# A two-layer decoder trunk: the four weight combinations of each seven-product chunk formed in place on VectorE instead of partly on GpSimd, with the VectorE and ScalarE queues reordered

## What was changed

All four combinations are made by VectorE in place in the raw weights: a21 <- a21+a22, a21 <- a21-a11, a11 <- a12-a21, a21 <- a22-a21. These are the four values of before (a22-((a21+a22)-a11) is a11-a21), up to rounding. `wsum` and GpSimd's `weight_sum` are gone; GpSimd's eight `keep_normalized` of a layer now stand one behind the other. VectorE's queue has the next chunk's combinations between its `lo7` calls, and `low_h` moves ahead of them. In ScalarE's queue `high_h` and `keep` move forward and `silu_sums` is cut in two, with `hi7(n, 4)` between the halves.

```diff
-        wsum = nc.alloc_sbuf_tensor_at("wsum", [P, 4, P], F32, offset=split_at + 4 * (SLOT + 1536))
...
-            return (a11, wsum[:], a11, wsum[:], a21, a12, a22)[b]
+            return (a11, a21, a21, a11, a21, a12, a22)[b]
...
@@ GpSimd @@
-            def weight_sum(n, part):
...
-                weight_sum(n0[2], 0)
-                weight_sum(n0[2], 1)
                 token_sum(r, 0)
...
                 for t in range(KD):
-                    for part in range(2):
-                        weight_sum(n0[3 + t], part)
                     keep_normalized(t)
-                for n in n1:
-                    for part in range(2):
-                        weight_sum(n, part)
...
@@ ScalarE, hi7 @@
-                if b in (1, 4):
-                    act.wait_ge(wsum_ready, 2 * i + (1 if b == 1 else 2))
-                if b in (2, 3):
-                    act.wait_ge(wdiff_ready, 2 * i + b - 1)
+                if b == 1:
+                    act.wait_ge(wdiff_ready, 4 * i + 1)
+                if 2 <= b <= 4:
+                    act.wait_ge(wdiff_ready, 4 * i + b)
...
@@ ScalarE, ffn @@
                     for c in range(first, s.n):
-                        copy_product(s, c, k, 0)
                         if c > 0:
                             hi7(ch[c], 6)
+                            high_h(s, c - 1, k - 1)
+                        copy_product(s, c, k, 0)
                         if n is not None:
                             hi7(n, 0)
                         copy_product(s, c, k, 1)
                         if n is not None:
                             hi7(n, 1)
                         copy_product(s, c, k, 2)
-                        if c > 0:
-                            high_h(s, c - 1, k - 1)
+                        if hf == 0:
+                            keep(2 * l, c - 3)
                         if n is not None:
-                            for b in range(2, 6):
-                                hi7(n, b)
+                            hi7(n, 2)
+                            hi7(n, 3)
                         else:
                             hi(f0)
-                        if hf == 0:
-                            keep(2 * l, c - 3)
-                        silu_sums(s, c)
+                        silu_first(s, c)
+                        if n is not None:
+                            hi7(n, 4)
+                        silu_second(s, c)
+                        if n is not None:
+                            hi7(n, 5)
...
@@ VectorE, in lo7 @@
-                if b < 2:
-                    a11, a12 = seven_source(c, 0), seven_source(c, 5)
-                    dve.wait_ge(wsum_ready, 2 * seven_index[c] + 2)
-                    if b == 0:
-                        ins = v.tensor_tensor(a11, wsum[:], a11, ALU.subtract)
-                    else:
-                        ins = v.tensor_tensor(wsum[:], a12, a11, ALU.subtract)
-                    ins.then_inc(wdiff_ready, 1)
-                    settled(dve, wdiff_ready)
+            def combine(c, j):
+
+                a11, a12, a21, a22 = (seven_source(c, b) for b in (0, 5, 4, 6))
+                if j == -1:
+                    dve.wait_ge(raw_loaded[c % NRAW], 32 * (c // NRAW + 1))
+                    ins = v.tensor_tensor(a21, a21, a22, ALU.add)
+                elif j == 0:
+                    ins = v.tensor_tensor(a21, a21, a11, ALU.subtract)
+                elif j == 1:
+                    ins = v.tensor_tensor(a11, a12, a21, ALU.subtract)
+                else:
+                    ins = v.tensor_tensor(a21, a22, a21, ALU.subtract)
+                ins.then_inc(wdiff_ready, 1)
+                settled(dve, wdiff_ready)
...
@@ VectorE, ffn, one chunk @@
                         if c > 0:
                             gated_second(s, c - 1)
                             lo7(ch[c], 5)
                             lo7(ch[c], 6)
+                            low_h(s, c - 1, k - 1)
                         if n is not None:
+                            combine(n, -1)
                             lo7(n, 0)
                             lo7(n, 1)
+                            combine(n, 0)
+                            combine(n, 1)
                         add12(s, c)
-                        if c > 0:
-                            low_h(s, c - 1, k - 1)
+                        if n is not None:
+                            lo7(n, 2)
                         add22(s, c)
                         if n is not None:
-                            lo7(n, 2)
+                            combine(n, 2)
+                            lo7(n, 3)
                         else:
                             lo(f0)
-                        if n is not None:
-                            lo7(n, 3)
                         gated_first(s, c)
                         if n is not None:
                             lo7(n, 4)
@@ VectorE, last two chunks of fo @@
                             for b in range(4 * (c - s.n + 2), 7 if c == s.n - 1 else 4):
+                                if b == 0:
+                                    combine(s.c0 + s.n, -1)
                                 lo7(s.c0 + s.n, b)
+                                if b == 1:
+                                    combine(s.c0 + s.n, 0)
+                                    combine(s.c0 + s.n, 1)
+                                if b == 2:
+                                    combine(s.c0 + s.n, 2)
```

More of the change, by code:

```diff
@@ L458, in trunk @@
         hi_done, lo_done = sem("hi_done"), sem("lo_done")
-        seven_hi, seven_lo, wsum_ready = sem("seven_hi"), sem("seven_lo"), sem("weight_sums_ready")
+        seven_hi, seven_lo = sem("seven_hi"), sem("seven_lo")
         product_filled, copied, u3_used, pre_ready = sem("product_filled"), sem("product_copied"), sem("u3_used"), sem("pre_ready")
-        wdiff_ready = sem("weight_differences_ready")
+        wdiff_ready = sem("weight_combination_ready")
         silu_ready = sem("silu_of_sums")
@@ L949, in ln_center @@
                     settled(pool, d_ready)
-            def weight_sum(n, part):
[L953 to L961, removed]
-                else:
-                    ins = pool.tensor_tensor(a21, a11, a21, ALU.subtract)
-                ins.then_inc(wsum_ready, 1)
-                settled(pool, wsum_ready)
             def gn_samples(r, hf):
@@ L992, in ffn_sums @@
             def ffn_sums(r):
-                n0, n1 = st[f"fi{r // 2}0"].chunks, st[f"fi{r // 2}1"].chunks
                 if r == 2:
@@ L1523, in copy_product, with silu_first @@
                 settled(act, copied)
-            def silu_sums(s, c):
+            def silu_first(s, c):
                 i = seven_index[s.chunks[c]]
-                g = s.g0 + 2 * c
                 sil = ff_buffers(s, c)[0]
@@ L1532, in silu_sums, with silu_second @@
                 settled(act, silu_ready)
+            def silu_second(s, c):
+                g = s.g0 + 2 * c
+                sil = ff_buffers(s, c)[0]
                 wait_filled(act, g)
@@ L1568, in ffn @@
                         hi7(ch[3], 5)
-                        silu_sums(s, 2)
+                        silu_first(s, 2)
+                        silu_second(s, 2)
                         first = 3
@@ L2596, in ffn @@
                         if l == 0:
+                            combine(ch[2], -1)
                             lo7(ch[2], 0)
@@ L2599, in ffn @@
                         if l == 1:
+                            combine(ch[2], -1)
                             lo7(ch[2], 0)
                         lo7(ch[2], 1)
+                        combine(ch[2], 0)
+                        combine(ch[2], 1)
                         token_low(l, 0)
@@ L2606, in ffn @@
                         lo7(ch[2], 2)
+                        combine(ch[2], 2)
                         low_h(s, 1, k0 + 1)
@@ L2615, in ffn @@
                         add22(s, 2)
+                        combine(ch[3], -1)
                         lo7(ch[3], 0)
                         lo7(ch[3], 1)
+                        combine(ch[3], 0)
+                        combine(ch[3], 1)
                         lo7(ch[3], 2)
+                        combine(ch[3], 2)
                         lo7(ch[3], 3)
```

## The computation

```python
D_MODEL, SEQ, DEC_BATCH, DEPTH = 1024, 512, 8, 2
D_FF = 2816
# u = x*(1+scale(c)) + shift(c);  x <- LayerNorm(ALPHA*x + (1+gate(c))*ffn(u))
def ffn(u, li):
    gate, up = jnp.split(u @ w_ffn_in[li], 2, axis=-1)
    return (jax.nn.silu(gate) * up) @ w_ffn_out[li]
```

## Baseline

| what | value |
|---|---|
| measured time, median of 3 runs | 1551.78 us (1549.71 to 1552.03) |
| profiled execution: its own time, its span | 1551.36 us, 1549.3 us |
| busy share TensorE, VectorE, ScalarE, GpSimd | 89%, 69%, 45%, 29% |
| chain that ended last: VectorE, TensorE, ScalarE, GpSimd | 34%, 28%, 5%, 1% of the span |
| GpSimd a21+a22 (L961), 128x512 | 40 times, median 1.296 us |
| GpSimd `keep_normalized` (L1018), 128x520 | 1.36 to 1.65 us each, one after each chunk of a first pass |
| stages of layer 0 in the trace | first pass of fi to about 622 us, fo to 686 us, second pass of fi from there |

### Its profile

The page is one execution under the profiler, slowest core; times in us unless marked ns, Lnnn a source line. Parts: engine busy times, 40 slices in busy tenths (PEclk is TensorE's granted clock), DMA queues, the critical chain, the costliest instruction groups (busy, mean ns, idle before and its releaser), DMA issues.

```text
span 1549.3 us, 30521 instructions
## 1 busy us (share of the span) xinstructions
PE 1376.3 (89%) x11764; PEld 1308.6 (84%) x11764; DVE 1070.4 (69%) x1599; ACT 700.7 (45%) x1180; POOL 456.3 (29%) x397
## 2 busy tenths in 40 slices
PE   4999978889997798989999989988968899899996
PEld 4899957666887698989999889988867889899995
DVE  4523268754757998449984888895769983499756
ACT  1211153234423666226653366892436661266524
POOL 2000031311174332012214536553553320133154
PEclk8999999899897899999999999998988999999998
DMA  9632296668330122323323212313402324233311
GB/s 319 213 95 55 84 334 236 234 244 303 112 109 1 55 81 75 105 80 109 100 76 111 82 41 90 108 36 98 136 1 55 100 71 115 82 85 97 94 38 56
DMA packets 213509, 175.04 MB, mean 113 GB/s; under 512 B 9079, under 2 KB 183932, under 8 KB 213252
## 3 DMA queue, kind: packets, MB, share of 16 engines
q1 hardware_dynamic: 208448, 160.13, 33.5%
q0 software_dynamic: 4800, 13.23, 2.5%
q10 hardware_dynamic: 140, 0.09, 0.0%
HBM read 167.87 MB, written 5.63 MB: 112 GB/s over the span
## 4 chain that ended last, share of the span: by engine, by line
DVE 34%; PE 28%; ACT 5%; issue 2%; POOL 1%; ACTq 0%; DVEq 0%; POOLq 0%
PE ps L3148 15%; DVE wlo L2257 12%; PE ps L3307 5%; PE ps L3157 4%; PE ps L3177 3%; DVE gn L2479 2%; ACT whi L1335 2%; DVE wsum L2265 2%; DVE raw L2263 2%; DVE hb L2577 2%; DVE wlo L2249 1%; DVE HL L2538 1%; DVE xc L2706 1%; DVE tL L2553 1%; DVE UL L2486 1%
## 5 line engine op out<-in xcount | busy, mean ns | idle before, releaser
L3307 PE MATMUL ps<-UH,whi 128*128 128x260 f32 x640 | 186.9, 292 | 28.6 <-DVE hb L2570 28.5
L1322 ACT ACTIVATE whi<-raw 128x1408 fp32r<-128x1408 f32 (+3 forms) x64 | 101.3, 1582 | 241.4 <-PE ps L3148 186.8
L2257 DVE TENSOR_TENSOR wlo<-raw,whi 128x512 fp32r<-128x512 f32 x200 | 187.1, 936 | 8.9 <-ACT whi L1335 2.2
L961 POOL TENSOR_TENSOR wsum<-raw 128x512 f32<-128x512 f32 x40 | 54.5, 1361 | 438.7 <-DVE wlo L2257 262.0
L3307 PE MATMUL ps<-UL,whi 128*128 128x260 f32 x640 | 183.4, 287 | 0.0
L3307 PE MATMUL ps<-UH,wlo 128*128 128x260 f32 x640 | 182.7, 285 | 0.0
L3307 PE MATMUL ps<-tH,whi 128*128 128x260 f32 x480 | 139.9, 292 | 34.8 <-DVE tL L2546 13.5
L1335 ACT ACTIVATE whi<-raw 128x512 fp32r<-128x512 f32 x200 | 126.4, 632 | 65.9 <-DVE raw L2263 37.3
L2249 DVE TENSOR_TENSOR wlo<-raw,whi 128x1408 fp32r<-128x1408 f32 (+3 forms) x64 | 130.6, 2040 | 36.4 <-ACT whi L1322 35.6
L3307 PEld LDWEIGHTS ps<-UH,whi 128*128 128x128 f32 x640 | 123.5, 193 | 35.5 <-issue 34.3
L3307 PE MATMUL ps<-tH,wlo 128*128 128x260 f32 x480 | 139.2, 290 | 0.0
(11 more groups left out here) (552 smaller groups left out, 3723.0 us busy)
## 6 DMA issues: line engine op xcount, KB each, us to landing
raw<-in_w_ada SPq DMA_DIRECT2D x96, 512.0 KB, 6.7
raw<-in_w_ffn_in SPq DMA_DIRECT2D x88, 512.0 KB, 5.1
raw<-in_w_in_even SPq DMA_DIRECT2D x24, 512.0 KB, 4.8
raw<-in_w_ffn_out SPq DMA_DIRECT2D x32, 384.0 KB, 4.1
raw<-in_w_ffn_out SPq DMA_DIRECT2D x32, 320.0 KB, 3.2
raw<-in_w_in_odd SPq DMA_DIRECT2D x20, 512.0 KB, 4.5
raw<-in_w_out_odd SPq DMA_DIRECT2D x16, 320.0 KB, 3.6
page<-in_cache_k POOLq DMA_DIRECT2D x16, 256.0 KB, 5.1
```

The costliest lines, as they stand in the source:

```text
L961: ins = pool.tensor_tensor(wsum[:], a21, a22, ALU.add)
L1322: ins = nc.scalar.activation(whi[w][:, 0:f], raw[c % NRAW][:, 0:f], ACT.Identity)
L2257: v.tensor_tensor(low, seven_source(c, b), high.bitcast(F32), ALU.subtract).then_inc(seven_lo, 1)
L3307: ins = T.matmul(out, wt[:, k], x, start=(b in (0, 1) and k == 0 and wt is wh and x is xh), stop=(k == 3 and wt is wl_), skip_group_check= ...
```

## Measured

Change in run time: -1.5%.

The changed kernel takes 1527.68 us (median of 4 runs, 1526.96 to 1528.46) against 1550.94 us for the kernel before (4 runs): ratio 0.985, 95% interval 0.9833 to 0.9867, so 23 us faster. Its profiled execution has a span of 1525.3 us, 24.0 us less than that of before.

A forecast was written before the change was run, and what follows sets the result against it. The prediction took VectorE's queue to set the pace in both fi passes. Its terms, 2 x (-9 first pass, -6 second-pass start, +4 multiplications and combinations), gave -22 us: 1530 us, 8 times in 10 between 1517 and 1543 us.

The forecast's parts named there:

- The step that VectorE sets the pace and is held up by GpSimd: Both fi passes: VectorE's queue sets the pace; in the second, GpSimd combining weights holds its splits up 1.5 us a chunk.
- The second pass staying at about 10.55 us a chunk: Second fi pass: two added VectorE combinations cost 1.4 us a chunk, the 1.5 us hold-up goes, so near 10.55 us.
- The first pass gaining 9 us a layer: First fi pass: some seven chunks gain 1.35 us each, with both passes at about 10.55 us; -9 us a layer.
- that third operation of GpSimd: First fi pass: the hold-up hits a third operation there, one reason given why this pass loses more time than the second.
- The pass change gaining 6 us a layer: Second pass's start: the sum, made in place during the last fo chunk, ends TensorE's 3.0 us wait and half pace; -6 us.
- The start of the first pass costing 4 us a layer: GpSimd's eight 1.65 us multiplications back to back, and four more combinations in chunks 2 and 3, cost +4 us a layer.
- The rival: Long splits are not GpSimd's doing; two more operations cost 1.4 us in 40 chunks: +44 us, 1596 us; slower 0.06.

## Review

### Why the prediction was right on the time, and where its terms were off

The main cause of the 23 us is that the combinations no longer wait for a busy slot. The sum of two weight quarters used to be written into a slot that TensorE still read: at each pass change until the last output-projection chunk was done, and once more ahead of layer 1's first pass. VectorE stood idle for that sum and GpSimd's second combination three times, for 8.9, 8.9 and 5.5 us. In place the combinations are made during the work before. The pass changes got 7.0 us shorter, 14 us in all; with only the wait put back there the kernel took 1542.6 us instead of 1527.7 us, and each was 6.0 us longer again.

The steps of the change, tried one after the other, agree. The new order of the queues alone gave 1554 us, against 1552 us for the kernel before. With the combinations in place as well, and GpSimd's multiplications still one a chunk, the kernel took 1529 us. Against the new order alone the pass changes were 7.0 us shorter each, the starts of the first passes 2.2 us (layer 0; by what is open) and 6.9 us (layer 1, where the wait of 5.5 us is gone), and the chunks no shorter, 11.67 us against 11.60 us in the first pass. Moving GpSimd's eight multiplications out of the chunks into one block made a first-pass chunk 1.0 us shorter, 6.0 us a layer, and the two starts 6.5 and 4.7 us longer; 1528 us against 1529 us is no clear difference. The new order gives nothing alone and is still needed: with the combinations in place and the old order the kernel took 1570 us, a chunk 12.73 us in the first pass and 11.87 us in the second.

**The step that VectorE sets the pace and is held up by GpSimd** held. The argument was that splits of 1.67 and 1.22 us instead of 0.69 us were VectorE waiting while GpSimd worked. With two GpSimd additions a chunk put back whose results nothing uses, a chunk took 11.65 us instead of 10.67 us and the kernel 1561 us (one run). With one GpSimd operation a chunk, of 1.50 us, one split took 1.69 us and the chunk 1.00 us more. The Trainium skill, page "SBUF — State Buffer", section "SBUF: two separate sides", says that VectorE and GpSimd share one pair of ports to SBUF as an exclusive lock, held for a whole instruction, which a VectorE operation with two SBUF inputs needs too; the trace agrees, with 1.65 to 1.69 us for such operations beside GpSimd, and 0.43 us, unchanged, for one with an input in PSUM.

**The second pass staying at about 10.55 us a chunk** was right in kind: 1.5 us of hold-up was exchanged for two operations of 0.69 us and the steps between them. It came out at 10.67 us against 10.61 us before, so each second pass lost 0.8 us, where the prediction's sum counted nothing.

**The first pass gaining 9 us a layer** was too much by 2 us. The prediction counted seven chunks at 1.35 us each. Six intervals gained, the first 1.0 us and the others 1.25 us, and the pass as a whole 7.2 us. VectorE's busy time in a chunk fell from 11.11 to 10.04 us, while there are now 16 operations instead of 14 with a step between each two. Of the 1.25 us the new order gave 0.3 us and the multiplication moved out of the chunk 1.0 us; the combinations themselves gave nothing (the chunk took 0.07 us more), as making them cost VectorE about what the hold-up had cost it. The prediction had that third operation of GpSimd in its sum, and the cost of moving it in a term of its own.

**The pass change gaining 6 us a layer** was 1 us short: 7.0 us. The cause given, a sum that could not be written before the last output-projection chunk was done, is the one that the run with the wait put back confirmed for about 6.0 us.

**The start of the first pass costing 4 us a layer** was mis-sized: it measured +6.0 us in layer 0 and -0.2 us in layer 1, +5.8 us for both instead of +8 us. In layer 0 the cost is GpSimd's block of eight operations alone and not the four added combinations: with the eight spread over the chunks the start took 51.9 us against 52.5 us before the change, though the combinations were all there. In layer 1 spreading them made the start 4.7 us shorter, so the block costs there too. What offsets it there is a term that the prediction did not have: the wait of 5.5 us for the busy slot, which stood ahead of layer 1's first pass and not of layer 0's, is gone. Behind that wait four VectorE operations had also run beside GpSimd's token sums, at 2.75 to 3.29 us each, and now two do. The wait is read from the trace; no run put it back alone. Two executions of the same code there differ by 1.4 us in this start and by 1.1 us, the other way, in the token mixer ahead of it, so the -0.2 us is good to about 1.5 us.

Put together, the terms measured 2 x -7.2 for the first passes, 2 x -7.0 for the pass changes, +5.8 for the starts and +1.6 for the second passes, -21 us, against a forecast of -22 us. The errors of the terms (3.6 us too much gain in the first passes, 2 us too little in the pass changes, 2.2 us too much cost at the starts, 1.6 us of loss in the second passes not counted) nearly cancelled, so that the time came out this close is in part luck. The remaining 2 to 3 us lie in stretches that the change does not touch, above all in 3.8 us ahead of the first changed instruction, which the other profiled executions did not repeat in full.

**The rival**, that the long splits are not GpSimd's doing and two more operations a chunk cost 44 us, is refuted by the two GpSimd additions that nothing used, which made the splits long again. But its outcome, a slower kernel, was nearer than the chances said: it did not take another mechanism, only the old order of the queues. With that order ScalarE waited 2.5 us a chunk for the fourth combination with the silu behind it, VectorE 2.1 us for the silu, and the kernel was 18 us slower than before the change. The prediction had named no price for keeping the old order.

### What to carry to other kernels

Where VectorE and GpSimd both work from SBUF and VectorE sets the pace, a GpSimd operation costs VectorE time: here 1.0 us for one of 1.5 us, and 1.5 us for the two combinations of a chunk, which VectorE makes itself in 1.4 us. So offloading them had saved nothing: a chunk of the second pass takes 10.61 us with it and 10.67 us without. Price a move between two in-order queues together with the order: look for the operation that now stands behind the moved one and that the other engine waits for. And look first at where a scratch tile lies: one that borrows a busy slot can put the whole prologue of the next stage behind the last chunk of this one, and here that was most of the gain. To find such a place, list what each engine waits for another in total and longest; three waits, 23.3 us together, told of it in the kernel before. Last, when a change has several parts, try them in steps: a gain in one stretch can be work moved to another, as with the eight multiplications.

### What the runs showed of the hardware that was not expected

How long VectorE is held follows less from GpSimd's busy time than from what VectorE has in hand. A held split or combination of 0.69 us ended 0.54 to 0.56 us after the GpSimd operation that it met, in the kernel before, in the changed one and in both with GpSimd work put back in the chunks. So two GpSimd additions that took 2.67 us together lengthened a chunk by 0.98 us, a single operation of 1.50 us by 1.00 us: in the first case VectorE ran an operation of 0.43 us with an input in PSUM in between, and met the second addition late.

GpSimd's operations vary too: in layer 0's second pass before the change its two combinations mostly took 1.44 and 1.62 us, against 1.27 us for the shortest of each. That VectorE's operations lengthen them is a guess; the two additions put back in such a chunk took 2.67 us together.
